# Weight splits ahead of tile copies, three tiles turned ahead of products, and norm sums ahead of a split, in a two-layer encoder step

**Profiler page.** One profiled execution on the slowest core, in us unless ns is written; L12 is line 12 of the kernel. 1 busy time (PEld: TensorE's weight loads), 2 busy tenths in 40 slices (PEclk: granted clock), 3 DMA queues, 4 the chain that ended last, 5 costly groups with the idle time before them and its releaser, 6 DMA issues.

```text
span 2519.0 us, 47282 instructions
## 1 busy us (share of the span) xinstructions
PE 2479.0 (98%) x19353; PEld 2390.0 (95%) x19353; DVE 1183.0 (47%) x1994; ACT 913.3 (36%) x1656; POOL 26.2 (1%) x60
## 2 busy tenths in 40 slices
PE   8999999999999999999999999999999999999999
PEld 8999999998698899999999999999976989999999
DVE  5444325435747644442364443253367567444323
ACT  4222224225745532232242222241267545222322
POOL 0000000000000000000000000000000000000000
PEclk9999999999999999999999999999999999999999
DMA  4432332433123123233222233334331322223332
GB/s 133 141 106 83 95 89 69 144 102 120 41 86 110 51 84 88 86 93 92 86 71 85 86 89 93 88 104 128 94 103 42 111 68 73 87 83 92 91 92 70
DMA packets 384898, 229.81 MB, mean 91 GB/s; under 512 B 7056, under 2 KB 371618, under 8 KB 384772
## 3 DMA queue, kind: packets, MB, share of 16 engines
q1 hardware_dynamic: 379972, 209.95, 28.4%
q0 software_dynamic: 4416, 16.85, 1.8%
q10 hardware_dynamic: 384, 1.25, 0.1%
HBM read 214.46 MB, written 18.79 MB: 93 GB/s over the span
## 4 chain that ended last, share of the span: by engine, by line
PE 92%; DVE 5%; ACT 1%; issue 1%; DMA 1%; ACTq 0%; DVEq 0%; SPq 0%
PE psum L701 79%; PE psum L676 4%; PE psum L1045 3%; PE psum L779 2%; PE psum L1098 1%; PE psum L714 1%; DVE u_lo L1657 1%; PE psum L1080 1%; DVE x L1706 1%; DVE y_mix L1703 0%; DVE w_lo L1662 0%; ACT w_hi L1293 0%; PE psum L1019 0%; DMA x_nat<-in_x_sample 0%; DVE sumsq L1680 0%
## 5 line engine op out<-in xcount | busy, mean ns | idle before, releaser
L701 PE MATMUL psum<-u_hi,w_hi 128*128 128x272 f32 x3840 | 810.8, 290 | 8.8 <-ACT w_hi L1293 3.6
L701 PE MATMUL psum<-u_lo,w_hi 128*128 128x272 f32 x3840 | 805.7, 289 | 0.0
L1293 ACT ACTIVATE w_hi<-w_raw 128x1024 fp32r<-128x1024 f32 (+1 forms) x326 | 365.3, 1122 | 1046.5 <-PE psum L701 1023.7
L701 PEld LDWEIGHTS psum<-u_hi,w_hi 128*128 128x128 f32 x3840 | 608.5, 189 | 12.8 <-ACT w_hi L1293 3.6
L701 PEld LDWEIGHTS psum<-u_lo,w_hi 128*128 128x128 f32 x3840 | 606.5, 188 | 0.0
L1662 DVE TENSOR_TENSOR w_lo<-w_raw,w_hi 128x1024 fp32r<-128x1024 f32 (+1 forms) x326 | 424.4, 1302 | 291.2 <-ACT w_hi L1293 291.2
L701 PE MATMUL psum<-u_hi,w_lo 128*128 128x272 f32 x3840 | 544.0, 289 | 0.0
L701 PEld LDWEIGHTS psum<-u_hi,w_lo 128*128 128x128 f32 x3840 | 506.4, 188 | 0.0
L701 PE MATMUL psum<-h_hi,w_hi 128*128 128x272 f32 x1408 | 301.3, 289 | 0.0
L701 PE MATMUL psum<-h_lo,w_hi 128*128 128x272 f32 x1408 | 300.7, 289 | 0.0
L701 PEld LDWEIGHTS psum<-h_hi,w_hi 128*128 128x128 f32 x1408 | 227.5, 189 | 0.0
(11 more groups left out here) (257 smaller groups left out, 2165.6 us busy)
## 6 DMA issues: line engine op xcount, KB each, us to landing
w_raw<-in_w_ffn_gu SPq DMA_DIRECT2D x176, 512.0 KB, 3.8
w_raw<-in_w_ffn_dn SPq DMA_DIRECT2D x64, 704.0 KB, 4.4
w_raw<-in_w_in SPq DMA_DIRECT2D x48, 512.0 KB, 3.7
w_raw<-in_w_out SPq DMA_DIRECT2D x16, 512.0 KB, 3.7
w_raw<-in_w_ckv SPq DMA_DIRECT2D x16, 512.0 KB, 3.7
bias_tab_dram<-bias_rev_dram POOLq DMA_DIRECT2D x8, 640.0 KB, 4.2
out<-k_nat POOLq DMA_DIRECT2D x4, 1024.0 KB, 5.0
out<-v_nat POOLq DMA_DIRECT2D x4, 1024.0 KB, 5.8
```

The costliest lines, as they stand in the source:

```text
L701: pe_last[0] = pe.matmul(psum[:, bank + part, 0:c1 - c0], weight[:, slot, b * 128:(b + 1) * 128], xs[:, c0:c1], start=start, stop=stop)
L1293: return act.activation(out, src, ACT.Copy, scale=scale)
```

**Starting point.**

| | before |
|---|---|
| time, median of 3 runs | 2524.85 us (2524.71 to 2525.36) |
| profiled execution | 2520.8 us, span 2519.0 us |
| TensorE (PE) busy | 2479.0 us, 98% of the span |
| VectorE (DVE) busy | 1183.0 us, 47% |
| ScalarE (ACT) busy | 913.3 us, 36% |
| chain that ended last | PE 92%, DVE 5%, ACT 1%, issue 1%, DMA 1% |
| granted TensorE clock, mean | 0.998 |

**Task.**

```python
def trunk_layer(l, x, mem_k, mem_v, cache, ...):
    g = norm_g[l]
    x = ffn_half(x, g[0], g[1], w_ffn_gu[l, 0], w_ffn_dn[l, 0])   # x + 0.5 * rmsnorm(swiglu(rmsnorm(x)))
    u = rmsnorm(x, g[2])
    qa, ka, va, qb, kb, vb = jnp.split(u @ w_in[l], 6, axis=-1)   # 1024 x 3072
    oa = band attention, 8 heads of 64
    ob = differential attention, 4 heads of 128, rmsnorm per head
    mix = concatenate([oa, ob]) @ w_out[l]                        # 1024 x 1024
    x = x + rmsnorm(mix, g[3])
    qc = rmsnorm(x, g[4]) @ w_cq[l]                               # 1024 x 512
    oc = cross_attend(qc, mem_k, mem_v) @ w_co[l]                 # 512 x 1024
    x = x + rmsnorm(oc, g[5])
    return ffn_half(x, g[6], g[7], w_ffn_gu[l, 1], w_ffn_dn[l, 1])
```

**Modification.** In the output projection, ScalarE and VectorE split the next weights of a slot before they keep a finished tile, but for the last tile. In the cross projection the same is done for two splits. TensorE turns tiles 4, 5 and 6 before the products of tile 4, and tile 7 before those of tiles 5 and 6. After the first feed-forward of a layer, VectorE sums the squares for the input norm before it splits the first of the next two weight slots.

```diff
@@ attention, TensorE
-                    if it["use"] == "out" and it["tile"] >= 5:
-                        late_out(l, it["tile"] - 1)
+                    if it["use"] == "out" and it["tile"] >= 6:
+                        late_out(l, it["tile"] - 2)
+                    if it["use"] == "out" and it["tile"] == 7:
+                        late_out(l, 6)
@@ output projection, ScalarE
                 act.wait_ge(chunk_done, 2 * (base + AT_OUT) + m + 1)
+                if m < KD - 1:
+                    cut_hi(base + AT_OUT + m // 2 + 1, m % 2)
                 keep_y(y_mix, l, 1, m, 3, OUT_BANK[m])
-                cut_hi(base + AT_OUT + m // 2 + 1, m % 2)
+                if m == KD - 1:
+                    cut_hi(base + AT_OUT + m // 2 + 1, m % 2)
@@ cross projection, ScalarE
             for j in range(2):
                 keep_cross(2 * j)
+                cut_hi(crossed + 1, j)
                 keep_cross(2 * j + 1)
-                cut_hi(crossed + 1, j)
@@ late_sums, VectorE
-            cut_lo(pair + 1, 0)
+            mixed = q % 4 == 1
+            if not mixed:
+                cut_lo(pair + 1, 0)
             fold_x(q, 0)
             if q:
                 dve.wait_ge(chunk_done, 2 * pair + 2)
             sum_x(q, 0)
             fold_x(q, 1)
             sum_x(q, 1)
+            if mixed:
+                cut_lo(pair + 1, 0)
             cut_lo(pair + 1, 1)
@@ output projection, VectorE
+                if m < KD - 1:
+                    cut_lo(base + AT_OUT + m // 2 + 1, m % 2)
                 add_y(l, 1, m)
-                cut_lo(base + AT_OUT + m // 2 + 1, m % 2)
+                if m == KD - 1:
+                    cut_lo(base + AT_OUT + m // 2 + 1, m % 2)
@@ cross projection, VectorE
+            cut_lo(crossed + 1, 0)
             add_y(l, 2, 1)
-            cut_lo(crossed + 1, 0)
             add_y(l, 2, 2)
+            cut_lo(crossed + 1, 1)
             add_y(l, 2, 3)
-            cut_lo(crossed + 1, 1)
```

**Effect.** Change in run time: -0.15%.

| | before | after |
|---|---|---|
| time, median (lowest to highest) | 2522.91 us (2518.53 to 2525.39), 19 runs | 2518.72 us (2515.47 to 2521.43), 19 runs |
| profiled execution, its span | 2520.8 us, 2519.0 us | 2515.63 us, 2513.9 us |
| TensorE busy | 2479.0 us, 98% | 2477.4 us, 99% |
| granted TensorE clock, mean of the profiled execution | 0.998 | 0.999 |

The ratio after to before is 0.9985, with a 95% interval of 0.9978 to 0.9991: 3.8 us faster (2.3 to 5.6 us, the interval times 2522.91). The change is within 0.2%. Note the kernel before: the three runs known at first (2524.71 to 2525.36) were at the slow end of its 19. One run of the last experiment's kernel took 10352.37 us at a mean granted clock of 0.213 and is in no ratio, while the median given there counts it.

The account below looks back on a forecast made before the run. TensorE, busy 98% of the span, was taken to bound the kernel wherever the change acts. Sum: 2 x (-1.2 output projection - 0.55 input norm + 0.35 cross projection) = -2.8 us, so 2522.0 us, range 2519.8 to 2524.6 us.

Parts of the forecast that it names:

- The forecast's own terms: Input norm: VectorE's 1.22 us split leaves, TensorE's 0.91 us wait goes, reciprocal queues behind both splits; -0.55 us a layer.
- The way to the slower side: Output projection and input norm gains return at TensorE's next hand-over, cross projection's wait stays: 2525.6 us; over 0.2% slower, chance 0.03.
- The rival: Set up in the experiments, whole kernel: gain mostly from fewer half-clock stretches near TensorE's short waits; no chance given.

Follow-up runs that it names:

- the last experiment's kernel: The changed kernel with the weight split put back ahead of the input norm's sums: 2520.14 us against 2522.2 us for the kernel before, ratio 0.9992 (0.9983 to 1).

**Why the prediction held for the change and missed the time.**

The main cause of the measured outcome, a ratio of 0.9985 (0.9978 to 0.9991), is that TensorE waits less for split weights in the output projection. With ScalarE's split ahead of its square and copy, the wait before the third chunk fell from 1.51 us to 0.48 us in each layer. The split order alone made the stage from the head tiles to that chunk 8.59 us long instead of 9.60, and putting the old order back in the changed kernel made it 9.38 us instead of 8.32. That is 1.0 us of the 1.69 us that a layer gains on balance. The times of the single edits are too close to the scatter to show this; the lengths of the stages do.

Step by step:

- *TensorE bounds every place the change acts, so only its waits can be won.* This held. Its busy time hardly moved (2479.0 to 2477.4 us), and the stages add up to 3.38 us for two layers against 3.8 us (2.3 to 5.6) measured.
- *The output projection gives 1.2 us a layer, 1.12 of it by the weight split ahead of the square and copy and 0.1 by turning three head tiles ahead of products.* The sum measured 1.28 us. The split alone gave 1.02 us, since the wait became 0.48 and not 0.39 us. The turns alone gave 0.25 us. The forecast saw that the third head tile must wait for the first one's bank, and that wait did stay (0.87 us before and after). It counted only the small wait ahead of the last tile's products, and not that the first pair of matmuls behind each turn or wait takes longer (0.52 us against 0.41 us), which now happens twice where it happened four times.
- *Summing the squares for the input norm ahead of a weight split gives 0.55 us a layer.* The size was low: the stage became 0.73 us shorter, with this edit alone and as what is lost without it. The forecast's own terms do not add up to 0.55 us either: the wait of 0.91 us less the 0.5 us by which the reciprocal was to come later is 0.41 us, and the split's 1.22 us less 0.5 us is 0.72 us, near what was measured. The reciprocal was indeed held behind both splits, but it ran 2.2 us after the last sum and not 2.4 us; two splits back to back took 2.35 us from 0.1 us before the last sum was done. The sums themselves came only 0.94 us earlier, as VectorE now waits 0.29 us for the first chunks. Of the rest, the turn of the inverse followed the reciprocal sooner: 0.24 us after its start where it was 0.36 us.
- *The weight split ahead of a copy in the cross projection costs 0.35 us a layer.* The stage became 0.32 us longer, and counted from its start tile 5 began 0.95 us later, as forecast. Tile 5 shares PSUM banks with piece 3, the fourth finished block, and now waits 0.81 us for that piece's copy, which stands behind a split of 1.06 us; the 0.42 us wait won at tile 6 pays for part of it. With this part alone the cost was the same, so the change would be about 0.6 us better without it (worked out from the stages; that kernel was not run).
- *So 2522.0 us, with a range of 2519.8 to 2524.6 us.* This is the step that failed: the kernel took 2518.72 us. The sum stood on 2524.85 us as the time of the kernel before. That was the median of three runs, 0.65 us apart, and 19 runs of the same kernel lie between 2518.53 and 2525.39 us with a median of 2522.91; two further sets, of 21 and 23 runs, have 2521.32 and 2522.2 us. About 1.9 us of the 3.3 us that were missed is that level. The other 1.4 us is the change, by medians (4.19 us measured, 2.8 us forecast): 0.6 us of it are the terms above, those for the norm's sums and the turned tiles above all, which were too small (3.38 us by the stages against 2.8 us), and 0.8 us stand in no stage and are within the scatter. The forecast difference of -2.8 us is a ratio of 0.9989, inside the measured interval, and the outcome was indeed within 0.2%.
- *The way to the slower side, waits that come back at the next hand-over.* It did not happen: the gains of the input and output stages stood in the profile up to the end of the layer (from the cross projection's norm to the next long block TensorE took 26.95 us before and 26.94 us after). Only the cross projection's new wait came.

The rival, that the gain is mostly a matter of fewer stretches at half clock, is not borne out. Such a stretch stood at the input norm in one kernel with the norm's sums ahead of the split and in none of the two layers of a kernel with the old order and its 0.91 us wait; over all eight profiles there were 5 in 10 passages of that norm with the old order and 1 in 6 with the new one. And the timed runs did not have a higher clock after the change: the mean granted clock is 0.9975 over the 19 runs of the changed kernel, and 0.9976 and 0.9973 over the two sets of 21 and 23 runs of the kernel before (the 19 that were timed beside it have no clock on record). At the same granted clock the changed kernel is faster by about what the stages give, 3.38 us (one run of the kernel before at 0.995 has no counterpart):

| mean granted clock of the run | 0.996 | 0.997 | 0.998 | 0.999 |
|---|---|---|---|---|
| before, mean us (runs) | 2524.41 (8) | 2522.37 (13) | 2521.07 (15) | 2519.45 (7) |
| after, mean us (runs) | 2520.60 (2) | 2519.10 (9) | 2518.02 (5) | 2516.00 (3) |
| difference, us | 3.81 | 3.27 | 3.05 | 3.45 |

The sets differ by some 0.9 us in their medians, so a small effect of the clock stays open.

**What to carry to other kernels.**

Where an engine does both the work that another engine is about to wait for and work that only clears up, put the first ahead, and then look for who waits for the second: in the output projection nobody did, in the cross projection the next tile in the same PSUM bank did and took back more than was won at its own place. Measure changes of a tenth of a per cent by the length of the stage between two events of the bounding engine, which repeated here to 0.05 us in the stages that the change touches, and not by the whole time, which varied by 7 us; where whole times are all there is, compare runs of the same granted clock. And give an absolute forecast the spread of many runs, not that of three close ones.

**What the runs showed of the hardware.**

The granted clock of TensorE fell towards half for a few microseconds at a handful of places, and not at the same ones in every profile. In the profile after, at 1980.82 TensorE had just waited 0.40 us and then ran twelve one-column matmuls of a norm for 1.50 us; the clock of the stretch from 1983 to 1985 was 0.57, and full again from 1987 to 1990. Full is 2.4 GHz, and 1.2 GHz is the level below. A row of the timeline, and then one of the windows view with all engines (PE, PEld, DVE, ACT, POOL, clock, DMA share, GB/s):

```profile
1980.82 1.50 PE L714 MATMUL psum<-ones,sumsq 128*128 128x1 f32 x12 [0.40 <-DVE sumsq L1685]
```

```profile
1983.00:1985.00 2.00, 2.00 (x13) 2.00 (x12) 0.14 (x1) 0.08 (x1) 0.00 (x0) 0.57 0.34 101
```

Layer 0 of the same execution passed the same place at full clock with the same wait of 0.40 us. Besides the last microseconds, behind TensorE's last matmul, the places were the end of the start-up (seven of eight profiles), the input norms, the memory projections behind the output norm (five of 16 passages) and the entries of the second feed-forward (three of 16). At the last of these it cost nothing: from the norm to the feed-forward's long block TensorE took 26.95 us with such a stretch and without one. Elsewhere such a place cost about 0.9 to 3.1 us, as much as a whole part of the change is worth in a layer or more. Of the 19 runs after, the two fastest had a mean granted clock of 0.999 (2515.47 and 2515.63 us), and the two at 0.996 took 2520.37 and 2520.83 us, though the slowest, 2521.43 us, was at 0.997. The Trainium skill, "TensorE: Matmul & The Clock Gate", Part 1, says that the default state of the clock is throttled, that activity releases it, and that the point of transition varies from run to run with the same kernel. The runs agree in that one program, the kernel after, had mean granted clocks from 0.996 to 0.999 in its 19 executions.
